# A two-layer hybrid trunk on 8 cores: when GpSimd's state product runs, where the output is read out, and who sends for weights

## The diff under test

In four places the order changes; no arithmetic changes. (1) POOL's second state product waits until all of this tile's masks are done (`e_mc`). (2) The read-out of `y` by `gpost` (DVE) stands ahead of the gating for its first half and ahead of the second keys for its second half; ACT's square of the first half of `y` stands ahead of the second `decays`, and waits for the first half of `e_Q` only. (3) POOL, no longer ACT, sends for layer two's weights, each group when PE has used the old one; POOL's load of layer one's `Wout` waits until the second tile's `xT` has landed. (4) After the last tile PE does the first eight steps of the second half of the output before it waits for `OhT`.

```diff
 # pe, end of a tile
+                else:
+                    Y1 = R[(15 * g + 14) % 4]
+                    y_part(Y1, 1, 0, 8)
+                    e.wait_ge(d_OhT, 16 * (m + 1))
+                    y_part(Y0, 0, 8, 16)
+                    y_part(Y1, 1, 8, 16)
 # act
-                    if last:
-                        e.wait_ge(d_cast, 16 * 24)
-                        e.wait_ge(p_kv, NT)
-                        e.wait_ge(p_f, 2 * NT)
-                        weights("qa")
-                        weights("kv")
-                        weights("f")
...
                 def y_squares(h):
                     e.wait_ge(p_y, 2 * m + h + 1)
                     e.wait_ge(e_z, m + 1)
-                    e.wait_ge(e_Q, 2 * min(g + 1, N))
+                    e.wait_ge(e_Q, min(2 * g + 1 + h, 2 * N))
...
-                    decays(1)
-                if m >= 0:
-                    y_squares(0)
-                    if m == NT - 1 and NL > 1:
-                        e.wait_ge(p_y, 2 * NT)
-                        e.dma_start(out=Wout[:], in_=wo2.rearrange("(c p) n -> p c n", p=128)).then_inc(d_w[1]["o"], 16)
-                if g < N:
+                if m >= 0:
+                    y_squares(0)
+                if g < N:
+                    decays(1)
                     weights_cur(1)
 # dve, end of a tile
                     keys(g, 0)
+                if m >= 0:
+                    y_times_g(m, 0)
+                if g < N:
                     gate_attention(g, 0)
-                if m >= 0:
-                    y_times_g(m, 0)
-                if g < N:
                     if later(g):
                         mask_prev(g, 1)
                     mask_cur(g, 1)
+                if m >= 0:
+                    y_times_g(m, 1)
+                if g < N:
                     keys(g, 1)
-                if m >= 0:
-                    y_times_g(m, 1)
 # pool
+            def weights(name, done, n):
+
+                c0, w = GROUPS[name]
+                e.wait_ge(done, n * NT)
+                e.dma_start(out=Win[:, :, c0:c0 + w], in_=w2[:, c0:c0 + w].rearrange("(c p) n -> p c n", p=128)).then_inc(d_w[1][name], 16)
...
-            e.dma_start(out=Wout[:], in_=w_out[0].rearrange("(c p) n -> p c n", p=128)).then_inc(d_w[0]["o"], 16)
...
+                last = g == NT - 1 and NL > 1
+                if last:
+                    e.wait_ge(d_cast, 16 * 24)
+                    weights("qa", p_qa, 2)
+                    weights("kv", p_kv, 1)
+                if g == 1:
+
+                    e.wait_ge(d_xT, 16 * 2)
+                    e.dma_start(out=Wout[:], in_=w_out[0].rearrange("(c p) n -> p c n", p=128)).then_inc(d_w[0]["o"], 16)
...
+                if last:
+                    weights("za", p_za, 2)
+                    weights("v", p_v, 2)
+                    weights("zh", p_zh, 2)
+                if m == NT - 1 and NL > 1:
+                    e.wait_ge(p_y, 2 * NT)
+                    e.dma_start(out=Wout[:], in_=wo2.rearrange("(c p) n -> p c n", p=128)).then_inc(d_w[1]["o"], 16)
                 if g < N:
                     queries(g, 0)
                     queries(g, 1)
...
                     if later(g):
 
                         e.wait_ge(e_Tq, np_(g) + 1)
+
+                        e.wait_ge(e_mc, 4 * (g + 1))
                         e.tensor_tensor(out=Tv, in0=Tv, in1=Xb[:, :, 0, 64:65].broadcast_to([128, 8, 128]), op=ALU.mult).then_inc(e_Sp, 1)
```

More of the change, by code:

```diff
@@ L415, in pe @@
                     y_part(Y0, 0, 0, 8)
+                if m >= 0 and g < N:
                     e.wait_ge(d_OhT, 16 * (m + 1))
                     y_part(Y0, 0, 8, 16)
-                if g < N:
                     qk_cur(g, 0)
-                if m >= 0:
-                    Y1 = ring(g, 14) if g < N else R[(15 * g + 14) % 4]
+                    Y1 = ring(g, 14)
                     y_part(Y1, 1, 0, 12)
-                if g < N and later(g):
-                    qk_prev(g, 1)
-                if m >= 0:
+                    if later(g):
+                        qk_prev(g, 1)
                     y_part(Y1, 1, 12, 16)
+                elif g < N:
+                    qk_cur(g, 0)
+                    if later(g):
+                        qk_prev(g, 1)
+                else:
[4 more added lines that the diff above has]
+                    y_part(Y1, 1, 8, 16)
                 if g < N:
@@ L438, in x_squares @@
                 e.activation(out=Xf[:, 0:1024], in_=xt[:], func=AF.Square, accum_out=ssx[:]).then_inc(e_xsq, 1)
-            def weights(name):
-                c0, n = GROUPS[name]
-                e.dma_start(out=Win[:, :, c0:c0 + n], in_=w2[:, c0:c0 + n].rearrange("(c p) n -> p c n", p=128)).then_inc(d_w[1][name], 16)
             x_squares(0)
@@ L454, in act @@
                 l = g // NT
-                last = g == NT - 1 and NL > 1
                 if g < N:
@@ L481, in act @@
                         e.activation(out=Qf[:, hs(h)], in_=M[2 + h][:], func=AF.Square).then_inc(e_osq, 1)
-                if last:
-                    weights("q")
                 if g < N:
@@ L489, in act @@
                 if g < N:
-                    if last:
-                        weights("za")
                     for h in range(2):
@@ L495, in act @@
                         e.activation(out=V[:, hs(h)], in_=R[(15 * g + 9 + h) % 4][:], func=AF.Copy).then_inc(c_V, 1)
-                    if last:
-                        weights("v")
                     for h in range(2):
@@ L501, in act @@
                         e.activation(out=gh[:, hs(h)], in_=R[(15 * g + 11 + h) % 4][:], func=AF.Silu).then_inc(c_gh, 1)
-                    if last:
-                        weights("zh")
                 def weights_prev(gq):
@@ L758, in dve @@
                     keys(g, 0)
-                    gate_attention(g, 0)
                 if m >= 0:
@@ L762, in dve @@
                 if g < N:
+                    gate_attention(g, 0)
                     if later(g):
@@ L765, in dve @@
                     mask_cur(g, 1)
-                    keys(g, 1)
                 if m >= 0:
                     y_times_g(m, 1)
+                if g < N:
+                    keys(g, 1)
         def pool(e):
@@ L841, in pool @@
                         x_root(g + 1)
+                    if last:
+                        weights("f", p_f, 2)
                 if g < NT - 1 and NL > 1:
@@ L863, in pool @@
                     e.tensor_tensor(out=Tv, in0=Tv, in1=qe[:].unsqueeze(2).broadcast_to([128, 8, 128]), op=ALU.mult).then_inc(e_Tq, 1)
+                if last:
+                    weights("q", p_q, 2)
                 if m >= 1:
                     y_root_and_sum(m - 1)
+                if last:
+                    weights("za", p_za, 2)
[4 more added lines that the diff above has]
+                    e.dma_start(out=Wout[:], in_=wo2.rearrange("(c p) n -> p c n", p=128)).then_inc(d_w[1]["o"], 16)
                 if g < N:
```

## What the kernel has to compute

```
def hybrid_layer(x, w_in, w_out, g_pre, g_post, lb, g_head, sinks):
    h = rms_norm(x, g_pre)
    q_h, f_h, i_h, z_h, q_a, k_a, v_a, z_a = split(h @ w_in)      # 1024 -> 5376 columns
    o_h = hgrn2(q_h, f_h, i_h, lb)        # gated linear recurrence, chunks of 64,
                                          # 8 heads, 128x128 state:
                                          # S_t = diag(f_t) S_{t-1} + (1 - f_t) i_t^T, o_t = S_t^T q_t
    o_h = rms_norm(o_h, g_head) * silu(z_h)
    o_a = sliding_window_attention(rotary(q_a), rotary(k_a), v_a, sinks)
                                          # 16 heads of 64 in 2 groups, window 128, blocks of 128:
                                          # each block sees itself and the block before, masked
    o_a = o_a * silu(z_a)
    y = concat(o_h, o_a) @ w_out          # 2048 -> 1024
    return x + rms_norm(y, g_post)

def reference(x, ...):                    # x: 16 x 2048 x 1024 float32
    for l in range(2):
        x = hybrid_layer(x, w_in[l], w_out[l], ...)
    return x
```

## The kernel as it stood

| what | value |
|---|---|
| time, median of 3 runs | 2634.37 us (2633.48 to 2637.57) |
| profiled execution: its time, its span | 2633.84 us, 2632.1 us on the slowest core (2618.6 to 2632.1) |
| mean granted TensorE clock, slowest core | 0.944 |
| PE busy | 2280.1 us, 87% of the span |
| DVE busy | 1653.1 us, 63% |
| ACT busy | 1374.8 us, 52% |
| POOL busy | 1305.8 us, 50% |
| PE waiting for DMA `xT<-xn`, span | 44.7 us in 2 waits, the longest 31.5 us |
| PE waiting for DVE `Gb` (the output read out, L638), span | 75.5 us in 121 waits |
| POOL's load of `Wout` at the start | 119.3 us from issue to landing |
| ACT's issues of layer two's `Win` (L443), 1299.6 to 1331.5 us | 6.96, 3.39, 4.62, 7.75 and 7.44 us |

### One profiled run, no edit

One profiled execution on the slowest core, in us unless ns is written; L12 is line 12 of the kernel. 1 busy time (PEld: TensorE's weight loads), 2 busy tenths in 40 slices (PEclk: granted clock), 3 DMA queues, 4 the chain that ended last, 5 costly groups with the idle time before them and its releaser, 6 DMA issues.

```text
span 2631.6 us, 66212 instructions; the slowest of 8 cores (2618.6 to 2632.1 us)
## 1 busy us (share of the span) xinstructions
PE 2280.1 (87%) x19856; PEld 1364.9 (52%) x19856; DVE 1653.1 (63%) x4536; ACT 1374.8 (52%) x2804; POOL 1305.8 (50%) x1696
## 2 busy tenths in 40 slices
PE   2389988998999899999858999999999899999986
PEld 1155555455555555555534555555555555555553
DVE  2266667667666765766666676676666656765764
ACT  0245545555555555556435455556555554555553
POOL 2045554555555555555434545555554555455554
PEclk8699999999999999999979999999999999999997
DMA  9944545465454545333565333333334333433332
GB/s 157 156 81 94 111 89 106 99 103 101 94 109 87 98 91 102 66 81 87 121 185 151 64 88 82 81 73 87 81 74 83 84 84 64 89 82 78 74 73 66
DMA packets 414570, 248.32 MB, mean 94 GB/s; under 512 B 370192, under 2 KB 372368, under 8 KB 413584
## 3 DMA queue, kind: packets, MB, share of 16 engines
q1 hardware_dynamic: 394512, 192.19, 34.7%
q0 software_dynamic: 10368, 34.61, 8.4%
q10 hardware_dynamic: 9344, 17.30, 2.1%
HBM read 156.99 MB, written 50.86 MB: 79 GB/s over the span
## 4 chain that ended last, share of the span: by engine, by line
PE 44%; ACT 21%; DVE 14%; issue 13%; DMA 3%; ACTq 1%; another core or an unknown queue 1%; DVEq 1%; POOL 0%; POOLq 0%; SPq 0%
PE R L250 24%; PE R L258 13%; ACT PTr L515 5%; ACT Gb L522 4%; ACT PTr L509 3%; ACT L509 2%; DVE O L618 2%; ACT Xb L528 2%; DMA Win<-w_in 2%; DVE PTr L625 2%; ACT Gb L539 2%; ACT Qb L532 1%; DVE Win L567 1%; ACT Qb L533 1%
## 5 line engine op out<-in xcount | busy, mean ns | idle before, releaser
L250 PE MATMUL R<-Win,xT 128*128 128x512 bf16 (+1 forms) x4608 | 1006.4, 371 | 110.2 <-DMA xT<-xn 44.9
L250 PEld LDWEIGHTS R<-Win,xT 128*128 128x128 bf16 x4608 | 431.8, 98 | 607.9 <-issue 186.6
L258 PE MATMUL R<-xT,Win 128*128 128x128 bf16 x8192 | 551.0, 233 | 64.9 <-DVE Gb L638 39.9
L258 PEld LDWEIGHTS R<-xT,Win 128*128 128x128 bf16 x8192 | 520.7, 105 | 78.6 <-issue 73.4
L631 DVE TENSOR_TENSOR PTr<-PTr,prv 128x512 bf16<-128x512 bf16 x240 | 188.3, 804 | 448.5 <-ACT PTr L509 444.7
L780 POOL TENSOR_TENSOR qt<-qs,Qb 128x256 bf16<-128x256 f32 x128 | 87.7, 685 | 565.1 <-ACT Qb L533 564.8
L340 PE MATMUL R<-Wout,OhT 128*128 128x512 bf16 x1024 | 255.7, 384 | 13.1 <-DMA OhT<-O 13.1
L340 PE MATMUL R<-Wout,OaT 128*128 128x512 bf16 x1024 | 247.5, 385 | 2.6 <-DVE Wout L574 1.9
L831 POOL TENSOR_TENSOR xn<-PTr 128x256 bf16<-128x256 f32 x128 | 93.2, 728 | 306.2 <-DVE PTr L591 306.0
L667 DVE TENSOR_TENSOR_SCAN Gb<-scm,Gb 128x520 f32<-128x520 bf16 x128 | 159.0, 1242 | 133.9 <-ACT Gb L522 133.9
L618 DVE SCALAR_TENSOR_TENSOR O<-M,rden,ga 128x64 bf16<-128x64 f32 x1024 | 208.3, 277 | 6.4 <-DVE rden L609 2.8
(11 more groups left out here) (96 smaller groups left out, 3791.4 us busy)
## 6 DMA issues: line engine op xcount, KB each, us to landing
xt<-x SPq DMA_DIRECT2D x64, 512.0 KB, 4.0
xr<-x SPq DMA_DIRECT2D x64, 512.0 KB, 4.7
x<-xr SPq DMA_DIRECT2D x32, 512.0 KB, 2.9
out<-xr SPq DMA_DIRECT2D x32, 512.0 KB, 2.9
w<-w_in POOLq DMA_DIRECT2D x16, 800.0 KB, 9.5
Win<-w_in POOLq DMA_DIRECT2D x6, 2048.0 KB, 62.5
Win<-w ACTq DMA_DIRECT2D x6, 2048.0 KB, 23.3
Wout<-w_out POOLq DMA_DIRECT2D x1, 4096.0 KB, 119.3
```

Of the source, the lines that this page charges most:

```text
L250: mm = e.matmul(P_[:, 0:n], lhsT=xT[:, c, :], rhs=Win[:, c, c0:c0 + n], start=(c == 0), stop=(c == 7))
L258: mm = e.matmul(P_[:, a * 128:(a + 1) * 128], lhsT=Win[:, c, c0 + a * 128:c0 + (a + 1) * 128], rhs=xT[:, c, :], start=(c == 0), stop=(c == 7))
```

## A guess before measuring

It set DVE and PE against each other at the tile's end, PE's slack turning into a wait for DVE. Tile gain 24 us plus once-only 10, 6 and 2 made 42 us, so 2592 us, range 2535 to 2628 us.

## Timing with the edit

Change in run time: +2.8%.

| what | before | after |
|---|---|---|
| time, median | 2635.63 us (2633.48 to 2637.57) | 2711.79 us (2706.91 to 2726.18) |
| ratio, 95% interval | | 1.0283 (1.0266 to 1.03), slower |
| core 7: span, mean granted clock | 2632.1 us, 0.944 | 2688.6 us, 0.954 |
| slowest core of the profiled execution | 2632.1 us | 2706.9 us |
| a regular tile on core 7, mean | 38.4 us | 39.5 us |

The forecast was 2592 us. The tile is the distance between two starts of one GpSimd operation that runs once a tile (`rsx`), over the 57 or 58 distances between 34.5 and 42.5 us; those of the start and of the change of layers are outside.

What follows compares the result with a forecast made beforehand.

Steps and rivals of the forecast that it cites:

- The masks lose their stall: DVE's two previous-window masks, second head group: 2.40 us beside GpSimd's state product, 0.92 or less without it; holding it saves 1.5 us.
- The read-out ahead of the gating costs 0.7 us before the masks: DVE before the masks: output read-out costs about 0.7 us, so the masks end about 1.0 us earlier.
- once-only parts: Outside regular tiles: weight issues off ScalarE 10 us, output weights not delaying second tile's transpose 6, eight matmuls at end 2.
- The keys stall, end about 1.1 us later, and the rotary products start 0.5 us later: DVE, second half's keys: the held product falls on them; they end 1.1 us later, rotary products start 0.5 later.
- PE comes 2 us earlier and waits for DVE, and the tile still gains 0.4 us: Scores' causal mask: DVE done near 726.3, PE there 2 us sooner or more; tile gains 0.4 us, 24 over 60 tiles.
- The sum: The prediction's reckoning: 24 us from the tiles plus 10, 6 and 2 us once only, 42 us in all, so 2592 us.
- The strongest way to slower: Scores' product: wait for DVE moves there, PE's clock falls, costing 1 us a tile more than gained: 2650 us; slower 0.09.

## Review

### Why the prediction was wrong

**The main cause.** The changed kernel is 2.8% slower because the second half of the output is read out between the masks and the second keys, just as GpSimd's product is released. The read-out takes one input from PSUM, and the product runs beside it unhindered; the keys behind it take both inputs from SBUF and stall for 1.4 us until the product ends (1.82 us in place of 0.41). With this one read-out put back behind the keys, and all else as in the change, the kernel took 2592.9 us instead of 2711.8. With the read-out left where the change put it and only the product held back until the keys are made, it took 2584.6 us: it is the meeting of product and keys that costs. The 119 us have two parts: the stall, 1.4 us in 60 tiles, 84 us, and a fall of PE's clock that the stall brings about: behind PE's wait for the masked scores it comes in 31 of 55 tiles of core 7 in the changed kernel, and in 2 with the product held back behind the keys. The second was measured by itself: with six extra matmuls ahead of PE's wait, which end the fall and leave the stall, the time came down by 59 us. The two sum to more than 119 because with the read-out put back the clock falls at another place. The regular tile of core 7 shows it: where the clock doesn't fall it takes 38.6 us in the changed kernel and 37.2 with the read-out put back; the mean is 39.5 in the one and 37.4 in the other, where the clock falls behind the masks in 29 of 55 tiles and costs 0.2 us a tile in the mean. So 1.4 us a tile are the stall, 0.85 the falls behind it, less the 0.2: 2.05 us, in 57 tiles 117 us, which is also the difference of the two spans (2688.6 and 2571.6 us).

The points of the prediction, one by one:

- *The masks lose their stall.* Right: 2.40 us for the two masks by `prv` became 0.75. Alone this is worth 95 us: the kernel before with nothing but the hold took 2538.8 us.
- *The read-out ahead of the gating costs 0.7 us before the masks.* Wrong in its reason. That read-out stood ahead of the masks already. What is new is that DVE waits 0.41 us for ScalarE's square. With the product held and only the first half's read-out (and square) moved, the time was 2592.9 us, against 2538.8 with the hold alone; the once-only parts, 5 to 6 us the other way, are in the first of them. So this move costs near 60 us, where 0.41 us in 60 tiles are 25. On core 7 some 40 of them are in the regular tiles: without a fall of the clock the tile is 37.2 us against 36.7 with the hold alone, where the clock never falls, and the falls behind the masks add the 0.2 us a tile told above. The rest was not taken apart.
- *The keys stall, end about 1.1 us later, and the rotary products start 0.5 us later.* The mechanism was right, the size was off (1.5 us less 0.7 is 0.8, not the 1.0 that the masks were said to end earlier, but that is not what failed): counted from the first mask of each tile, the rotary products start at 14.2 us and started at 13.95, so 0.25 us later.
- *PE comes 2 us earlier and waits for DVE, and the tile still gains 0.4 us.* This is the step that failed, in sign. The wait is there: 95.5 us for the masked scores against 11.2. But PE had hardly any of the lateness that was to pay for it. The sum read it from one tile, in which PE starts the product of the scores 1.55 us after DVE is done with their mask. Of the 55 regular tiles of core 7 in which the state's product runs only one other is like it (1.46 us); in the rest PE starts from 0.2 us before to 0.8 us after. And the sum took the masked scores for the end of DVE's chain, where behind them stands the bf16 copy of the state, 0.68 us more: for this PE had already been waiting in 26 tiles (11.5 us), and in all but those two of the others it came at most 0.3 us after it. So DVE's chain was the limit before, or within 0.3 us of it, and its 0.25 us go straight into the tile: where the clock holds, most tiles take 38.6 us against 38.4. Instead of 24 us gained, some 15 are lost (0.25 us in 60 tiles).
- *The strongest way to slower: the wait moves to the scores' product and the clock falls there, 1 us a tile, 2650 us.* This is what happened, at its price. The sum itself put the fall at nothing, though it forecast the wait. In 31 of those 55 tiles of core 7 (35 on core 1) the clock falls to near 1.2 GHz behind that wait, in the part of the tile where PE is the limit, and costs 1.7 us: 0.9 us a tile in the mean, and 59 us with the extra matmuls as the measure. It was named and given too small a chance, and its 2650 us leaned on the 24 us of gain that weren't there.
- *Once-only parts: 18 us.* They were smaller. By the trace of core 7 the first 160 us are 4.5 us longer, the change of layers 9.8 us shorter and the end 2.4 us shorter: 8 us; by a run with these parts alone, 5 to 6 us. The start was of the wrong sign: the load of `Wout`, sent for later, now falls on the second tile, where PE waited 12.78 us for the transposed keys (that the load is what held them up is inferred from the two falling together).

The account for core 7, from the starts of the same operation in both traces: the regular stretches 24.6 us longer in layer one and 39.6 in layer two, the start 4.5 longer, the change of layers 9.8 and the end 2.4 shorter, in all 56.5 us, which is 2688.6 less 2632.1.

The Trainium skill's page "SBUF — State Buffer", section "Who interferes with whom", says that a DVE instruction with two SBUF inputs contends with a GpSimd instruction that reads SBUF, that one with at most one SBUF input (outside the 2-port modes) doesn't, and that the order of issue decides who blocks. The traces agree: the key of 0.41 us stalls to 1.82 and the read-out from PSUM, 0.69 us, does not; and where the keys come first it is the product that is drawn out, to 2.28 us in the mean. On the order of issue they agree only in part, as a product recorded 0.04 us ahead of a mask was drawn out too.

The mean granted clock would have misled: it rose from 0.944 to 0.954 on core 7 while the kernel became slower. Before, the clock fell at the masks in 41 of the 55 tiles, where PE ran 32 matmuls in 3.57 us and still came at most 0.3 us after DVE's chain (but for the two tiles above); now it falls less often, mostly at a place where PE has no time to give.

What stays open: why the clock falls in one tile and not in its neighbour with the same waits. And it was not tried how the second half's read-out can come early without parting masks and keys.

### What to carry to other kernels

When GpSimd work is moved off one DVE instruction, look at which DVE instruction with two SBUF inputs it meets next, and put such instructions back to back: here a single read-out from PSUM between the masks and the keys cost 119 us of 2712. Find the limit by the last wait of the chain, not by the last but one: a copy of 0.68 us behind the masked scores turned a forecast gain into a loss. And when a wait of PE moves, price the fall of the clock at its new place: the same half clock cost at most 0.3 us in all but two tiles where PE would have waited anyway, and 1.7 us a tile where PE is the limit.

### What the runs showed of the hardware that was not expected

- DVE instructions with two SBUF inputs that follow one another closely don't let a GpSimd product in: it began 0.22 us after the start of the first key and took 2.29 us instead of 1.91, and the second key still took 0.42 us. One DVE instruction of 0.69 us that reads PSUM is enough to let it in.
- The recorded starts don't tell who blocks whom: a product recorded 0.04 us ahead of a mask was the one that was drawn out, to 3.23 us, while four masks ran at their usual 0.4 us each.
- PE's clock fell in 31 of 55 tiles behind waits of 1.27, 0.73, 1.53 and 0.60 us, with matmuls between them. With the 1.53 us filled by six matmuls it stayed at 2.4 GHz (granted clock 1.00 over 200 us), and filling a wait with work whose result is thrown away made the kernel 59 us faster. The Trainium skill's page "TensorE: Matmul & The Clock Gate", Part 1, calls the throttled state the default that activity releases; that agrees with this run.
